# Masks of the dilation-16 attention pattern: added by TensorE before, multiplied by GpSimd after, with the values one block further behind

**Trace summary.** How to read it: one execution, slowest core, us unless ns; L and a number is a source line. 1 busy time by engine, 2 the same in 40 slices (tenths; PEclk the granted TensorE clock), 3 DMA queues, 4 the chain that set the end, 5 groups by cost and what they waited for, 6 DMA issues and landing times.

```text
span 1329.1 us, 22318 instructions; the slowest of 8 cores (1321.4 to 1329.1 us)
## 1 busy us (share of the span) xinstructions
PE 1268.4 (95%) x6731; PEld 625.3 (47%) x6838; DVE 814.9 (61%) x1144; ACT 550.5 (41%) x971; POOL 301.7 (23%) x220
## 2 busy tenths in 40 slices
PE   0699999999999999999999999999999999999998
PEld 0244444444444444444444444467777544444443
DVE  5637779979797358999820688356767444122121
ACT  3344435454554444444412444378878541000000
POOL 0100000000000006887730577514242300000000
PEclk9899999999999999999999999999999999999999
DMA  9987296424252892533154361186669789555565
GB/s 200 229 273 213 100 302 153 160 68 162 69 162 64 210 193 74 122 84 79 55 126 113 111 155 55 53 239 179 194 191 304 187 201 193 157 153 151 151 152 146
DMA packets 114613, 205.44 MB, mean 155 GB/s; under 512 B 9538, under 2 KB 83012, under 8 KB 102724
## 3 DMA queue, kind: packets, MB, share of 16 engines
q1 hardware_dynamic: 108708, 169.92, 41.8%
q0 software_dynamic: 5792, 34.10, 16.0%
HBM read 187.74 MB, written 50.33 MB: 179 GB/s over the span
## 4 chain that ended last, share of the span: by engine, by line
PE 85%; DMA 6%; DVE 4%; SPq 2%; issue 2%; ACT 0%; DVEq 0%; ACTq 0%; POOLq 0%
PE ps_pacc L875 33%; PE ps_py L1145 17%; PE ps_pacc L871 12%; PE ps_pacc L900 8%; PE ps_psc L987 3%; PE ps_pnum L1022 3%; PE ps_psc L983 3%; PE ps_pden L1024 3%; DMA sb_wbf<-w_in 2%; DMA sb_xq_t<-x_t 2%; SPq L713 2%; PE ps_pss L966 1%; DMA sb_TB<-dft 1%; PE ps_pt L1055 1%; DMA sb_xq<-x_t 1%
## 5 line engine op out<-in xcount | busy, mean ns | idle before, releaser
L875 PE MATMUL ps_pacc<-sb_hTa,sb_wbf 128*128 128x512 bf16 x2004 | 449.7, 379 | 2.4 <-issue 0.2
L875 PEld LDWEIGHTS ps_pacc<-sb_hTa,sb_wbf 128*128 128x128 bf16 x2048 | 200.4, 98 | 241.9 <-issue 0.8
L1506 DVE TENSOR_TENSOR sb_yo<-ps_py,sb_xr 128x512 f32<-128x512 f32 x64 | 44.3, 692 | 172.1 <-PE ps_py L1145 112.0
L765 POOL TENSOR_TENSOR sb_t<-sb_ot,sb_cosT 64x512 f32<-64x512 bf16 x80 | 114.5, 1431 | 52.5 <-DVE sb_ot L1439 36.0
L745 POOL DMA_DIRECT2D sb_wbf<-w_in x24 | 13.3, 557 | 490.5 <-PE ps_pacc L875 337.2
L1299 DVE TENSOR_TENSOR sb_xacc<-sb_xacc,sb_sqb 128x512 f32<-128x512 f32 x140 | 96.9, 692 | 40.3 <-ACT sb_sqb L1159 27.6
L1264 ACT ACTIVATE sb_PT<-ps_psc 128x512 bf16<-128x512 f32 x192 | 108.5, 594 | 29.5 <-PE ps_psc L987 29.4
L1145 PE MATMUL ps_py<-sb_wo,sb_mixA 128*128 128x512 bf16 x503 | 119.8, 379 | 0.5
L1145 PE MATMUL ps_py<-sb_wo,sb_mixF 128*128 128x512 bf16 x500 | 119.3, 379 | 0.6
L768 POOL TENSOR_TENSOR sb_ot<-sb_t 64x512 bf16<-64x512 f32 x80 | 101.9, 1274 | 77.1 <-DVE sb_t L1451 76.7
L1196 ACT ACTIVATE sb_sq<-ps_pacc 128x512 bf16<-128x512 f32 x80 | 47.8, 597 | 147.7 <-PE ps_pacc L875 144.0
(11 more groups left out here) (131 smaller groups left out, 1775.4 us busy)
## 6 DMA issues: line engine op xcount, KB each, us to landing
sb_xq<-x_t SPq DMA_DIRECT2D x36, 1024.0 KB, 11.2
sb_wbf<-w_in POOLq DMA_DIRECT2D x24, 1024.0 KB, 12.0
sb_xr<-x_own SPq DMA_DIRECT2D x64, 256.0 KB, 4.7
y<-sb_yo SPq DMA_DIRECT2D x64, 256.0 KB, 3.1
VR<-sb_ot SPq DMA_DIRECT2D x64, 128.0 KB, 2.5
sb_xq<-w_u SPq DMA_DIRECT2D x8, 1024.0 KB, 9.0
KS<-sb_ot SPq DMA_DIRECT2D x64, 128.0 KB, 2.3
sb_kT<-KS SPq DMA_DIRECT2D x8, 1024.0 KB, 8.6
```

The source lines that it names most:

```text
L765: h.tensor_tensor(out=t1[p][:], in0=ot[it.ot][0:64, :], in1=cosT[:, tsl], op=ALU.mult).then_inc(s_t1, 1)
L875: m = h.matmul(pacc[a][:], lhsT=wbf[:, sl, c, 128 * it.sub:128 * it.sub + 128], rhs=src[:, c, :], start=c == 0, stop=c == 15)
```

**Timings so far.**

| what | us |
|---|---|
| median of 3 runs | 1328.02 (1327.61 to 1339.98) |
| the profiled execution's own time | 1330.63 |
| its span on the slowest core | 1329.1 (all cores 1321.4 to 1329.1) |
| TensorE busy in the span | 1268.4 (95%) |
| one attention head (from one wait of TensorE for VectorE's sums to the next) | 21.5 |
| TensorE's waits for values from 832 to 1040 us: for VectorE's sums, for an exponential | 1.5 (7 times), 0.9 (once) |
| GpSimd per head: reordering, gate product | 3.97, 4.11 |

**Reference program.**

```python
DILATED_PATTERNS = ((128, 1), (512, 4), (2048, 16))
def _dilated_window_branch(q, k, v, window, dilation):
    half = window // (2 * dilation)          # 64 keys on each side
    ...
    scores = jnp.einsum('brnqhd,brnkhd->brnhqk', qblk, kb) * scale
    valid = (jnp.abs(rel) <= half) & (key_pos >= 0) & (key_pos < L)
    scores = jnp.where(valid, scores, -jnp.inf)
    p = jnp.exp(scores - m);  s = jnp.sum(p, axis=-1)
    o = jnp.einsum('brnhqk,brnkhd->brnqhd', p / s, vb)
...
attn = attn * silu(g_a)
y = x + concat([attn, fourier * silu(g_f)]) @ w_out
```

**Change tried.** The masks of the blocks of dilation 16 are stored as 1 and 0 instead of 0 and -30000. TensorE leaves their mask matmul out; the matmuls of keys x queries of such a block each open their own columns. After the exponential, GpSimd multiplies PT by the mask in place, and the values of these blocks wait for that product. The values follow the scores by four blocks instead of three, and the quotients (Ln, Exp, product, gate) come one block later. GpSimd's loop now runs block by block, and the gate product is done in four quarters of 512 columns, between the mask products.

```diff
+QUOTIENT_AT = {n + 1: quarter for n, quarter in QUOTIENT_AT.items()}
...
+FACTOR = [block["d"] == 16 for block in BLOCKS]
+N_FACTOR = sum(FACTOR)
+FACTOR_COLS = slice(0, 1024)
+LAG = 4
+def factors_before(n):
+    return N_FACTOR * (n // N_BLOCKS) + sum(FACTOR[:n % N_BLOCKS])
...
             # GpSimd
-            for hd in range(8 + 1):
+            for n in range(8 * N_BLOCKS + 13):
+                hd, b = n // N_BLOCKS, n % N_BLOCKS
+                if 1 <= n <= 8 * N_BLOCKS and FACTOR[(n - 1) % N_BLOCKS]:
+                    first = BLOCKS[(n - 1) % N_BLOCKS]["mask"]
+                    h.wait_ge(s_pt, n)
+                    if n < N_BLOCKS:
+                        h.wait_ge(d_mk, 16)
+                    h.tensor_tensor(out=PT[(n - 1) % NP][:], in0=PT[(n - 1) % NP][:], in1=mk[:, first:first + 512],
+                                    op=ALU.mult).then_inc(s_factor, 1)
+                if b == 0 and hd < 8:
+                    h.wait_ge(d_hq[hd % 2], 16 * (hd // 2 + 1))
...
+                    h.tensor_copy(out=q16[:].rearrange("p (r m) -> p r m", r=16),
+                                  in_=qT[hd % 2][:].rearrange("p (m r) -> p r m", r=16)).then_inc(s_q16, 1)
...
-                if hd >= 1:
-                    h.wait_ge(s_nD, 4 * hd)
-                    h.wait_ge(d_ga, 16 * hd)
-                    h.tensor_tensor(out=mixA[:, hd - 1, :], in0=accN[(hd - 1) % 2][:], in1=gaT[:],
+                if n - 2 in QUOTIENT_AT:
+                    done, part = QUOTIENT_AT[n - 2]
+                    cols = slice(512 * part, 512 * part + 512)
+                    h.wait_ge(s_nD, 4 * done + part + 1)
+                    h.wait_ge(d_ga, 16 * (done + 1))
+                    h.tensor_tensor(out=mixA[:, done, cols], in0=accN[done % 2][:, cols], in1=gaT[:, cols],
                                     op=ALU.mult).then_inc(s_mixA, 1)
...
             # TensorE, scores
-            h.matmul(psc[n % NPS][:], lhsT=ident[:], rhs=mk[:, block["mask"]:block["mask"] + 512], start=True, stop=False)
+            if not FACTOR[b]:
+                h.matmul(psc[n % NPS][:], lhsT=ident[:], rhs=mk[:, block["mask"]:block["mask"] + 512],
+                         start=True, stop=False)
...
-                             rhs=queries(qT[sl], q16, p), start=False, stop=last)
+                             rhs=queries(qT[sl], q16, p), start=FACTOR[b], stop=last or FACTOR[b])
...
             # TensorE, values
-            h.wait_ge(s_pt, n + 1)
+            if FACTOR[b]:
+                h.wait_ge(s_factor, factors_before(n) + 1)
+            else:
+                h.wait_ge(s_pt, n + 1)
...
-            for n in range(8 * N_BLOCKS + 3):
+            for n in range(8 * N_BLOCKS + LAG):
...
-                if n >= 3:
-                    pe_values(h, (n - 3) // N_BLOCKS, (n - 3) % N_BLOCKS)
+                if n >= LAG:
+                    pe_values(h, (n - LAG) // N_BLOCKS, (n - LAG) % N_BLOCKS)
...
             # VectorE
-            for n in range(8 * N_BLOCKS + 10):
-                if 3 <= n < 8 * N_BLOCKS + 3 and BLOCKS[(n - 3) % N_BLOCKS]["last"]:
-                    dve_group(h, (n - 3) // N_BLOCKS, (n - 3) % N_BLOCKS)
+            for n in range(8 * N_BLOCKS + 11):
+                if LAG <= n < 8 * N_BLOCKS + LAG and BLOCKS[(n - LAG) % N_BLOCKS]["last"]:
+                    dve_group(h, (n - LAG) // N_BLOCKS, (n - LAG) % N_BLOCKS)
...
     # the host's masks
-    return ((m - 1.0) * 30000.0).astype(BF)
+    added = (m - 1.0) * 30000.0
+    added[:, FACTOR_COLS] = m[:, FACTOR_COLS]
+    return added.astype(BF)
```

More of the change, by code:

```diff
@@ L503, in build @@
         s_mixA = sem("s_mixA")
+        s_factor = sem("s_factor")
         s_XR = sem("s_XR")
@@ L705, in sp_program @@
                 if hd >= 1:
-                    h.wait_ge(s_mixA, hd)
+                    h.wait_ge(s_mixA, 4 * hd)
                     h.dma_start(out=gaT[:], in_=GAS[hd]).then_inc(d_ga, 16)
@@ L794, in pool_program @@
                     pool_rotate(h, ITEMS[n - 2])
-            for hd in range(8 + 1):
-                if hd == 1:
+            for n in range(8 * N_BLOCKS + 13):
[9 more added lines that the diff above has]
+                    h.wait_ge(d_hq[hd % 2], 16 * (hd // 2 + 1))
+                    if hd == 0:
+                        h.wait_ge(s_rot, N_QK)
+                    if hd >= 1:
+                        h.wait_ge(s_sc, N_BLOCKS * hd)
+                    h.tensor_copy(out=q16[:].rearrange("p (r m) -> p r m", r=16),
+                                  in_=qT[hd % 2][:].rearrange("p (m r) -> p r m", r=16)).then_inc(s_q16, 1)
+                if n == N_BLOCKS:
                     h.wait_ge(s_acc, N_IT)
@@ L803, in pool_program @@
                     h.memset(xr0[:], 0.0).then_inc(s_XR, 1)
-                if hd == 8:
+                if n == 8 * N_BLOCKS + 1:
                     h.wait_ge(s_pv, 8 * N_BLOCKS)
@@ L812, in pool_program @@
                     h.tensor_copy(out=zp[:, :, 0:100:32], in_=zs[:]).then_inc(s_zp, 1)
[L813 to L816, removed]
-                    if hd >= 1:
[L818 to L821, removed]
-                    h.wait_ge(s_nD, 4 * hd)
-                    h.wait_ge(d_ga, 16 * hd)
-                    h.tensor_tensor(out=mixA[:, hd - 1, :], in0=accN[(hd - 1) % 2][:], in1=gaT[:],
+                if n - 2 in QUOTIENT_AT:
[4 more added lines that the diff above has]
+                    h.tensor_tensor(out=mixA[:, done, cols], in0=accN[done % 2][:, cols], in1=gaT[:, cols],
                                     op=ALU.mult).then_inc(s_mixA, 1)
             h.wait_ge(d_TB[0], 32)
-            h.wait_ge(s_mixA, 8)
+            h.wait_ge(s_mixA, 32)
             pool_load_wo(h, 1)
@@ L1093, in pe_program @@
             h.wait_ge(d_mk, 16)
-            for n in range(8 * N_BLOCKS + 3):
+            for n in range(8 * N_BLOCKS + LAG):
                 if n < 8 * N_BLOCKS:
                     pe_scores(h, n // N_BLOCKS, n % N_BLOCKS)
-                if n == 3:
+                if n == LAG:
                     h.wait_ge(s_ln, N_QK)
                     h.wait_ge(s_zev, 17)
-                if n >= 3:
-                    pe_values(h, (n - 3) // N_BLOCKS, (n - 3) % N_BLOCKS)
+                if n >= LAG:
+                    pe_values(h, (n - LAG) // N_BLOCKS, (n - LAG) % N_BLOCKS)
             pe_channel_maps(h)
@@ L1257, in act_program @@
             act_proj(h)
-            for n in range(8 * N_BLOCKS + 9):
+            for n in range(8 * N_BLOCKS + 10):
                 if n < 8 * N_BLOCKS:
@@ L1464, in dve_group @@
                 if hd >= 2:
-                    h.wait_ge(s_mixA, hd - 1)
+                    h.wait_ge(s_mixA, 4 * (hd - 1))
                     h.wait_ge(s_nD, 4 * (hd - 1))
```

**Effect.** The edit cost 1.1% of the run time.

The changed kernel takes 1344.57 us in the median and the kernel before, run beside it, 1329.71; the ratio is 1.0106, with a 95% interval of 1.0085 to 1.0127. That is 14 us slower (1328 x 0.0106), where 4 us faster was forecast, and outside the range of 1313 to 1337.

What follows compares the result with a forecast made beforehand. TensorE was taken to set the pace in attention: 1328 us - 13.8 for removed mask matmuls + 11 for waits on GpSimd's products = 1325 us, stated as 1324, range 1313 to 1337.

Steps and rivals of the forecast that it cites:

- The saving: TensorE in attention: eight mask matmuls per head removed, 64 x 0.216 us = 13.8 us, all on the path.
- The mechanism: Attention values: TensorE waits for GpSimd's mask products at block 10 and, behind a gate quarter, block 11; 1.55 us a head.
- the give-back: TensorE's waits at blocks 10 (0.15 us) and 11 (1.4): 1.55 us in seven heads, 11 us given back.
- A product of 512 columns: GpSimd between exponential and values: about 1.03 us each, from 4.1 us for the gate product's 2,048 columns.
- Later pairs just fit.: Mask products of the pairs after blocks 10 and 11 arrive in time, so TensorE waits nothing there.
- The comparison with a whole head: GpSimd in attention has room over a head: 8.1 us now, 8.2 more, of some 20; in time it hasn't.
- The strongest way to slower: GpSimd products take 1.4 us; blocks 10, 11, 15, 19 wait, 3.6 us a head, 25 in all; near 1340 us.

**Why the prediction was wrong.**

**Main cause.** The masks left TensorE as forecast, but each mask product puts 1.2 to 1.6 us of GpSimd between the exponential and the values, in one queue with the gate product, and TensorE stood for it 26.6 us longer than before in the attention, against 13.8 us of matmuls saved. With the products cut to 2 of 512 columns and all else as changed, the attention took 158.8 us instead of 181.9 on a core at full clock; with the masks back on TensorE and all else as changed, 169.1, against 169.7 before. So the product itself, in its place, is the cause, and the longer lag and later quotients are not. That is 12.2 of the 14.1 us that the attention lost in the mean of the cores; the other 1.9 came with a lower clock (below).

The blocks of dilation 16, whose masks moved, are 10 and 11, 14 and 15, 18 and 19, 22 and 23 of a head's 24. In seven of the eight heads the head before is finished meanwhile: VectorE multiplies its numerators by the reciprocals in four quarters (the quotient product), and GpSimd multiplies each quarter by the gate.

**The saving: right.** 64 mask matmuls at 0.216 us are 13.8 us. On a core at full clock the stage adds up: 169.1 (masks back, with 3.6 us of standing) - 13.8 + (30.3 - 3.6) = 182.0 us, and 181.9 were measured.

**The mechanism: right for the first pair, too small there, and wrong for the later pairs.** The prediction said that TensorE would wait at block 10, and above all at block 11, where a gate quarter stands between the two products. It did, in all seven heads that carry quotients. The failed step is the give-back: 0.15 us at block 10, 1.4 at block 11 and nothing at the later pairs, 1.55 us a head and 11 in all. It was 0.37, 1.96 and 1.3 us, 3.6 a head and 25 in all. Three things make the difference:

- *A product of 512 columns was put at 1.03 us, a quarter of the gate product's 4.11.* It takes 1.16 undisturbed, as a quarter of the gate product does. From 4.11 us for 2,048 columns and 1.16 for 512, such a product costs by estimate 0.98 us per 512 columns and 0.18 us fixed; one of 2 columns took 0.21. Dividing a long instruction's time by four leaves the fixed part out. The product of block 10 took 1.25 us, since VectorE's quotient product overlapped its start, and TensorE started 0.15 us after its end; the wait there was 0.37 us in the mean instead of 0.15.
- *Nothing was put for VectorE.* The product of block 11 took 1.61 us, in every head, because VectorE's quotient product (both inputs in SBUF) ran beside it. With that instruction cut to 2 columns the mask product took 1.15 us and TensorE's wait there fell to 1.49. With both terms the wait at block 11 was 1.96 us, not 1.4.
- *"Later pairs just fit."* They didn't: 0.26 us at block 15, 0.61 at 18, 0.43 at 19, 1.3 us a head, the largest of the three. The last gate quarter waits for VectorE's quotient product, and that stands behind the group's sums, which wait for the values of block 11: in one head the values at 942.15 us, the sum at 943.00, the quotient product at 944.94, the quarter at 946.13 and the product of block 18 at 947.26. Two products with a quarter also take 3.4 us of GpSimd (941.97 to 945.38), where TensorE needs 3.1 for the four blocks from one pair to the next. And once the first product of a pair is late, the second follows it after 1.13 us, but TensorE reaches its block after 0.69: that is the 0.44 us at block 19.

**The comparison with a whole head: of no use.** The prediction set GpSimd's 16 us of work against a head of some 20. Measured, the work is 18.3 us a head (products 9.6, quarters 4.7, reordering 4.0) and the head 22.7, so it does fit. But all products lie in 14 of 24 blocks, and three of the four gate quarters among them. With the quarters moved behind both products of a pair, the wait at block 11 fell from 1.96 to 0.37 us, but TensorE, no longer held there, caught up with GpSimd at the next pairs: 9.0 us came back of the 20 that I expected.

**The strongest way to slower: near in its number, partly by luck.** The prediction gave it as products of 1.4 us, waits at blocks 10, 11, 15 and 19, 3.6 us a head and 1340 us, and gave a chance of 0.12 to a loss of over 1%. The waits at these four blocks came, and 3.6 us a head. But the products took 1.16 us undisturbed and 1.22 in the mean, not 1.4, the long one at block 11 was VectorE's doing, and the 0.61 us at block 18 was not on the list. The evidence against 1.03 us was there: no GpSimd product of 512 columns in the trace took as little as 1.03 us, and those of 64 partitions in the projection took 1.27 and 1.43 in the mean, 1.15 at least.

**A part that was not thought of: the clock.** In the profiled execution one core kept the full clock throughout the attention and took 181.9 us; the others had dips and took up to 185.1. These 0 to 3.2 us, 1.9 in the mean, come on top; on the slowest core, with two dips, they are 0.6 us. The prediction put nothing for it. The kernel before and the six variants of the changed one had a granted clock of 1.00 on every core from 870 to 1015 us. Rows of core 2, start and duration, then the window of the stage, where the granted clock is the third figure from the end:

```profile
891.57 0.41 PE L1013 MATMUL ps_psc<-sb_q,sb_kT 128*128 128x128 bf16 x4
893.82 0.53 PE L1051 MATMUL ps_pnum<-sb_PT,sb_VA 128*128 128x128 bf16 x4 [1.84 <-POOL sb_PT L817]
894.14 0.63 PE L1053 MATMUL ps_pden<-sb_PT,sb_ones 128*128 128x512 bf16 x1
894.57 0.64 PE L1008 MATMUL ps_psc<-sb_mk,sb_ident 128*128 128x512 bf16 x1
```

```profile
866.00:1046.00 180.00, 164.26 (x1418) 118.79 (x1417) 116.78 (x151) 136.12 (x241) 134.45 (x99) 0.93 0.68 200
```

**What stays open.** Whether a placement exists that keeps the 13.8 us: with one product per pair and the other mask on TensorE, 6.9 us of matmuls came off and the attention took 169.6 us against 169.7 before, with 0.8 us a head lost at block 14 behind a gate quarter. Moving both the second products and the quarters was not tried.

**What to carry to other kernels.**

When work moves off the bottleneck engine into a chain that this engine waits for, price the chain at its tightest place: distance in time from the producer to the consumer, against each instruction in the in-order queue between them, and the work of that stretch alone, not that of a whole period. Price a short instruction from a short one, or from two sizes for the fixed part, and look for instructions of the neighbour engine that run in the same tenths of a microsecond. And expect that taking away the longest wait exposes the next ones: here 11 us less at one block were worth 9.

**What the runs showed of the hardware that I had not expected.**

**VectorE and GpSimd hold each other up.** VectorE in the changed kernel, core 1:

```profile
940.30 0.69 DVE L1519 TENSOR_TENSOR sb_accN<-sb_accN,sb_accD 128x512 f32<-128x512 f32 x1 [0.81 <-ACT sb_accD L1305]
943.00 1.07 DVE L1503 TENSOR_TENSOR sb_accN<-ps_pnum,sb_accN 128x512 f32<-128x512 f32 x1 [2.00 <-PE ps_pden L1053]
944.94 0.99 DVE L1519 TENSOR_TENSOR sb_accN<-sb_accN,sb_accD 128x512 f32<-128x512 f32 x1
```

The quotient product at 940.30 runs when GpSimd's mask product starts at 940.40, and the latter takes 1.61 us instead of 1.16. VectorE's started first. The one at 944.94 finds GpSimd in the middle of two mask products (943.09, 2.29 us for both) and takes 0.99 us instead of 0.69: the one that comes second takes longer. The group sum at 943.00 has one input in PSUM and one in SBUF and takes its usual 1.07 us beside the same mask products, which lose nothing. On one core the seven products that overlapped the quotient product by 0.6 us took 1.61 to 1.62 us and the seven that began while it was ending, 0.23 us of overlap, 1.25 to 1.26. With the quotient product cut to 2 columns, that tiny instruction took between 0.15 and 1.16 us: the long ones began 0.02 us after a mask product and ended with it. This agrees with the Trainium skill, "SBUF — State Buffer", "Who interferes with whom": "A DVE instruction with two SBUF inputs contends with a GpSimd instruction that reads SBUF", while one with at most one SBUF input, outside the two-port modes, doesn't.

**These GpSimd products have a fixed part of about 0.2 us** (0.18 from the two sizes, 0.21 for a product of 2 columns), so that splitting the gate product into quarters cost 0.5 us of GpSimd's time a head even undisturbed (4 x 1.16 = 4.64 instead of 4.11).
